# A third PSUM bank for the attention outputs of the first two chunks, with their output projection moved into chunk 2

## The chip, the cores and the metric

One Trainium2 chip, all 8 cores. Each core runs the same program on its own batch element (batch 8), with no traffic between cores. The metric is the device time of the slowest core in microseconds; lower is better. Traces and rows below are of the slowest core of the profiled execution, core 4, unless another is named. Engines: PE is TensorE, DVE is VectorE, ACT is ScalarE, POOL is GpSimd, SP issues DMAs. PSUM has 8 banks here, `PS[0]` to `PS[7]`, each 128 partitions of 512 float32.

## The reference, cut to what matters

One decoder layer: an RMS norm, one input projection, two token mixers side by side (a gated linear recurrence, and sparse attention with three branches), and one output projection into the residual stream. The change touches the attention and the output projection alone.

```python
# per head: three branches with ALiBi, each a masked softmax times V
o_c = softmax(q @ kc.T) @ vc            # compressed blocks (127 keys)
imp = p_c @ overlap                     # -> score -> top 8 of 32 blocks, per KV group
o_s = softmax(q @ k_selected.T) @ v     # selected blocks
o_w = softmax(q @ k_window.T) @ v       # window of 512
o = g[..., 0:1] * o_c + g[..., 1:2] * o_s + g[..., 2:3] * o_w
nsa_out = o * silu(z)
x = x + concatenate([lru_out, nsa_out], -1) @ w_out   # 1024 x 1024
```

8 heads of 64 in 2 KV groups, sequence 2048, model width 1024.

## The kernel before

Everything is written transposed (channels on partitions, tokens along the free axis). After the norm, the input projection and the recurrence, the attention runs over four chunks c of 512 query tokens (loop `for c in range(4)`). A chunk is a list of units, one score tile each: a unit is a score matmul into `PS[r]`, r in turn 0, 1, 2 (`emit_S`, line 851, with a mask matmul of 128 columns, line 857, on diagonal tiles; lines 843 and 846 for the compressed unit), an exp on ACT into a buffer `PT[r]` (`emit_exp`, lines 867 and 863), and a PV matmul (`emit_PV`, line 934, or 881 for the compressed unit). V carries columns of ones, so the PV matmul leaves the output in partitions of one half of a bank and the row sums in the other half.

First come, for each of the 8 heads, one compressed unit and its window units (4 in chunk 0, 8 later): below this is the w stage, and one head of it a round. Then, for each head, a group of selected-block units (4, 8, 12, 16 in chunks 0 to 3): the s stage. A chunk has 72, 136, 168 or 200 units. The heads of a KV group share the top-k: after the fourth compressed unit of a group, DVE runs the importance and top-k operations (lines 889 to 916), six units later PE transposes the result (line 920), and DVE and POOL copy it into the query's mask rows (lines 923 and 927). The selection is applied as a mask, so the s stage runs over all key tiles.

All units of one head and branch accumulate in one output bank, `PS[3 + o]`, with o alternating between 0 and 1. When a group's last PV matmul has been issued, `epilogue` follows one or two units later: a gate matmul into `PS[5]` (line 747), the reciprocal of the row sums (as Ln and Exp on ACT, lines 750/753 and 757; in the s stage of chunks 2 and 3 as RECIPROCAL on DVE, line 755), a product on DVE of reciprocal and gate (line 758, which reads `PS[5]`), a product on DVE of output and weight (line 763 or 766, the last read of the output bank), a sum on POOL (line 768), and after the last branch the product with the gate path into `catT` (lines 775 to 779).

The output projection of chunk c-1 (`outproj_slots`) is woven into chunk c as filler: at each unit the next slot of the filler is taken. For each of 8 blocks of 128 output channels there are 8 slots with one matmul each (line 798) into `PS[7]`, one slot with the eviction on DVE (line 805, which adds the residual input and is followed by a store), and `gap` = 5 empty slots. The residual block is loaded by a DMA on SP's queue at a block's first slot, into one of two buffers; SP runs through its list in order. Where the filler is used up, and at each unit of chunk 0, a dummy matmul of 256 columns into `PS[7]` is issued instead (line 962, `NDUM`). The projection of the last chunk follows after the loop over banks 0 to 3.

All engines run their own instructions in program order. `Sched` puts semaphore waits in front of an instruction for the data that it reads and for the buffers that it overwrites; for PSUM keys it also orders readers on different engines. So a wait in front of a PE instruction holds everything behind it on PE.

Of the kernel before, what the change touches and what calls it, by code (L numbers as in the profile page):

```python
# [17 lines left out]
NDUM = 256  # L18
# [188 lines left out]
def build(debug=(), stop_after=None, branches=(0, 1, 2)):  # L207
    nc = bass.Bass("TRN2", target_bir_lowering=False)
    es = ExitStack()
    with es:  # L210
# [46 lines left out]
        cb = sb("cbs", [128, 640], BF16)  # L257
        mc = sb("mcs", [128, S], BF16)
# [15 lines left out]
        PS = [ps("ps%d" % i) for i in range(8)]  # L274
# [59 lines left out]
        for kc in range(8):  # L334
            for tg in range(4):
# [3 lines left out]
                      reads=xkeys(kc), writes=(("T1", j),))  # L339
                sc.op("pe", lambda e: e.matmul(PS[tg][:, :], ones, t1, start=(kc == 0), stop=(kc == 7)),  # L340
                      reads=(("T1", j), "cb"), writes=(("ps", tg),))
        for tg in range(4):
            sc.op("act", lambda e: e.activation(rstd[:, tgs(tg)], PS[tg][:, :], AF.Ln, bias=eps_ap, scale=1.0 / D),
                  reads=(("ps", tg), "cf"), writes=(("rstd", tg),))
            sc.op("act", lambda e: e.activation(rstd[:, tgs(tg)], rstd[:, tgs(tg)], AF.Exp, scale=-0.5),  # L345
                  reads=(("rstd", tg),), writes=(("rstd", tg),))
# [388 lines left out]
        rI = small[:, 8:12]  # L735
        m8 = small[:, 16:48]
        gctr = [0]

        def epilogue(h, c, br, o, last_br):
            cols = slice(c * 512, (c + 1) * 512)  # L740
# [2 lines left out]
            Rt_, Wt_, Tm_ = TS[j]  # L743
            P_ = slice(0, 64)
            R_ = slice(64, 128)
            ORS = PS[3 + o]
            sc.op("pe", lambda e: e.matmul(PS[5][:, :], selh_v[:, 3 * h + (0, 2, 1)[br], :], SIG[:, cols], start=True, stop=True),  # L747
                  reads=(("SIG", c), "selh"), writes=("psG",))
            if br == 0 and c == 0:
# [37 lines left out]
        def outproj_slots(tc, banks, gap):  # L787
            tcs = slice(tc * 512, (tc + 1) * 512)
            for cc in range(8):
                i2 = octr[0] % 2  # L790
                bk = banks[octr[0] % len(banks)]
                octr[0] += 1
                for kc in range(8):
                    def mm(kc=kc, cc=cc, i2=i2, bk=bk):
                        if kc == 0:
                            sc.dma("sp", xre[i2], xT[cc * 128:(cc + 1) * 128, tcs], (), (("xre", i2),), "xre%d" % i2)
                        rkeys = (("cat", kc),) if kc < 4 else (("cat", kc, tc),)
                        sc.op("pe", lambda e: e.matmul(PS[bk][:, :], w_outb[:, kc, cc * 128:(cc + 1) * 128],  # L798
                                                       catT[:, kc * S + tc * 512:kc * S + (tc + 1) * 512],
                                                       start=(kc == 0), stop=(kc == 7)),  # L800
                              reads=("w_outb",) + rkeys, writes=(("ps", bk),))
                    yield mm

                def ev(cc=cc, i2=i2, bk=bk):
                    sc.op("dve", lambda e: e.tensor_tensor(ost[i2], PS[bk][:, :], xre[i2], ALU.add),  # L805
                          reads=(("ps", bk), ("xre", i2)), writes=(("ost", i2),))
                    sc.dma("sp", yT[cc * 128:(cc + 1) * 128, tcs], ost[i2], (("ost", i2),), (), "ost%d" % i2)
                yield ev
                for _ in range(gap):
                    yield None  # L810

        for c in range(4):
            cols = slice(c * 512, (c + 1) * 512)
            filler = outproj_slots(c - 1, [7], 5) if c >= 1 else iter(())
            units = []

            def branch_units(kind, br, h):
# [52 lines left out]
            def emit_PV(u, r):  # L870
# [3 lines left out]
                rb = 64 - pb  # L874
                if u["first"]:
                    gctr[0] += 1
                u["o"] = gctr[0] % 2
                o = u["o"]
                ORS = PS[3 + o]
                if u["kind"] == "c":  # L880
                    sc.op("pe", lambda e: e.matmul(ORS[:, :], vctok[0:127, g * 128:(g + 1) * 128], PT[r][0:127, :],
                                                   start=True, stop=True),
# [59 lines left out]
            for i_, u in enumerate(units):  # L942
# [14 lines left out]
                    deferred.remove(d_)  # L957
                emit_PV(u, r)
                act_ = next(filler, "done")
                if act_ == "done" or c == 0:  # L960
                    if NDUM:
                        sc.op("pe", lambda e: e.matmul(PS[7][:, 0:NDUM], ident, mc[:, 0:NDUM], start=True, stop=True),  # L962
                              reads=("cb", "mc"), writes=(("ps", 7),))
                elif act_ is not None:
                    act_()
                if u["last"]:
# [77 lines left out]
```

How the kernel before makes its waits and increments, by code:

```python
    def _deps(self, E, reads, writes):  # L39
        toks = []
        me = E["name"]
        for r in reads:
            t = self.lastw.get(r)
            if t is not None and not (t[2] == "pe" and me == "pe"):
                toks.append(t)
            if is_psum_key(r):
                for t in self.readers.get(r, ()):
                    if t[2] != me:
                        toks.append(t)
        for w in writes:
            t = self.lastw.get(w)
            if t is not None and t[2] != me:
                toks.append(t)
            for t in self.readers.get(w, ()):
                if t[2] != me:
                    toks.append(t)
        need = {}
        for t in toks:
            k = id(t[0])
            if k not in need or need[k][1] < t[1]:
                need[k] = (t[0], t[1])
        for k, (sem, val) in need.items():
            if E["waited"].get(k, 0) < val:
                E["obj"].wait_ge(sem, val)
                E["waited"][k] = val
# [8 lines left out]
    def op(self, eng, fn, reads=(), writes=()):  # L74
        E = self.E[eng]
        self._deps(E, reads, writes)
        ins = fn(E["obj"])
        E["cnt"] += 1
        ins.then_inc(E["sem"], 1)
        self._commit([E["sem"], E["cnt"], eng], reads, writes)
# [24 lines left out]
    def wait_all_dma(self, q, dkeys):  # L105
        E = self.E[q]
        for dk in dkeys:
            ds = self.dsems[dk]
            E["obj"].wait_ge(ds[0], ds[1])
```

## Time and profile before

| | |
|---|---|
| median of 2 runs | 924.82 us (924.76 to 924.88) |
| profiled execution | 929.68 us; span of its slowest core 928.6 us |
| spans of the 8 cores | 914.2 to 928.6 us |
| PE busy (matmul) | 626.5 us, 67% of the span |
| ACT busy | 584.7 us, 63% |
| DVE busy | 480.1 us, 52% |
| POOL busy | 240.4 us, 26% |
| dummy matmuls, line 962 | 240, 67.1 us busy |
| projection matmuls, line 798 | 256 (249 recorded), 96.1 us busy with the records' overlap |
| load of a residual block (256 KB) | median 4.8 us from issue to landing |
| store of an output block (256 KB) | median 4.6 us |

The table's busy times come from one profiled execution, on its slowest core. Matmul records overlap, since the engine is pipelined: a matmul of 512 columns has a record of about 0.38 us at full clock, but the next one starts sooner, so costs are read from start to start. The attention takes from 414.5 us to 880 us of the span, the last projection the rest.

### The profile page before, as it was taken

The page shows a single profiled execution, that of the slowest core. Times are in us where ns is not written, and L with a number is a line of the kernel's source. Part 1 is how long each engine was busy: PE and PEld are TensorE (multiplying, and loading weights), DVE is VectorE, ACT ScalarE, POOL GpSimd, SP SyncE. Part 2 cuts the span into 40 slices and gives each one's busy share as a digit, 9 for nine tenths or more (in the row PEclk, how much of TensorE's full clock was granted, in tenths as well). Part 3 has the DMA queues.
Part 4 walks back from the last instruction along what each step waited for, and adds up shares of the span by engine and source line. Part 5 has one row for each costly group of instructions (what it writes and reads, how often), then busy time and mean ns, then how long its engine had stood idle before and what let it go on. Part 6 is the DMA issues. An engine that isn't in the chain of part 4 may idle for free.

```text
span 928.6 us, 11959 instructions; the slowest of 8 cores (914.2 to 928.6 us)
## 1 busy us (share of the span) xinstructions
PE 626.5 (67%) x3284; PEld 300.6 (32%) x3345; DVE 480.1 (52%) x739; ACT 584.7 (63%) x1048; POOL 240.4 (26%) x213
## 2 busy tenths in 40 slices
PE   0334576666635677996577678877699876899670
PEld 0001222222223232443344343444345433345320
DVE  0048668685953555115655654245567565465411
ACT  1450667675635566447778777987789677789500
POOL 1004243333412700001256213432124312123300
PEclk9999887878677999998889998999999989999965
DMA  9937000000330200014001122112130022210043
GB/s 225 295 72 102 1 0 1 0 0 2 46 46 0 45 14 1 1 25 79 1 1 24 24 46 57 36 24 47 23 69 23 2 45 46 47 46 1 1 82 89
DMA packets 19855, 39.19 MB, mean 42 GB/s; under 512 B 2194, under 2 KB 8722, under 8 KB 18510
## 3 DMA queue, kind: packets, MB, share of 16 engines
q1 hardware_dynamic: 11502, 28.07, 12.3%
q0 software_dynamic: 8288, 10.34, 7.8%
q8 instruction: 30, 0.49, 0.2%
q14 instruction: 35, 0.29, 0.1%
HBM read 40.36 MB, written 8.39 MB: 52 GB/s over the span
## 4 chain that ended last, share of the span: by engine, by line
PE 47%; DVE 19%; ACT 14%; issue 10%; DMA 8%; POOL 1%; SPq 1%; DVEq 1%; ACTq 0%; POOLq 0%
PE ps L663 11%; PE ps L934 10%; PE ps L851 9%; DMA A<-xT 7%; PE ps L798 5%; DVE A L758 3%; PE ps L962 3%; DVE A L495 2%; ACT A L753 2%; PE ps L857 2%; DVE siluz L542 2%; DVE A L408 2%; DVE A L349 2%; ACT A L757 2%; PE ps L747 1%
## 5 line engine op out<-in xcount | busy, mean ns | idle before, releaser
L867 ACT ACTIVATE A<-ps 128x512 bf16<-128x512 f32 (+3 forms) x544 | 249.7, 494 | 54.8 <-PE ps L857 28.5
L934 PE MATMUL ps<-A,vtok 128*128 128x512 bf16 (+3 forms) x521 | 179.5, 345 | 75.5 <-DVE small L889 58.5
L663 PE MATMUL ps<-A 128*128 128x512 bf16 (+1 forms) x720 | 194.3, 425 | 50.1 <-DMA A<-w_in 22.3
L851 PE MATMUL ps<-A 101*128 101x512 bf16 (+3 forms) x544 | 186.6, 346 | 1.8 <-ACT A L867 0.9
L768 POOL TENSOR_TENSOR A<-A 64x512 f32<-64x512 f32 x64 | 80.6, 1259 | 285.6 <-DVE small L889 168.6
L663 PEld LDWEIGHTS ps<-A 128*128 128x128 bf16 (+1 forms) x736 | 76.2, 107 | 161.4 <-issue 101.0
L758 DVE TENSOR_TENSOR A<-A,ps 64x512 f32<-64x512 f32 x96 | 66.2, 690 | 118.1 <-ACT A L757 84.3
L798 PE MATMUL ps<-catT,A 128*128 128x512 bf16 x249 | 96.1, 427 | 14.0 <-POOL catT L779 6.9
L934 PEld LDWEIGHTS ps<-A,vtok 128*128 128x128 bf16 x544 | 55.2, 102 | 139.5 <-issue 114.5
L857 PE MATMUL ps<-cbs 128*128 128x128 bf16 x352 | 80.9, 230 | 0.0
L755 DVE RECIPROCAL A<-ps 64x512 f32<-64x512 f32 x16 | 53.8, 3361 | 39.1 <-PE ps L962 29.2
L962 PE MATMUL ps<-mcs,cbs 128*128 128x256 bf16 x240 | 67.1, 280 | 4.0 <-issue 1.9
L851 PEld LDWEIGHTS ps<-A 101*128 101x128 bf16 x544 | 54.8, 101 | 37.3 <-issue 7.0
L757 ACT ACTIVATE A<-A 64x512 f32<-64x512 f32 x80 | 50.1, 626 | 7.6 <-ACT A L753 0.4
L495 DVE SCALAR_TENSOR_TENSOR A<-ps,vecs,T 64x512 bf16<-64x512 f32 x48 | 36.0, 749 | 31.1 <-ACT T L492 28.8
L349 DVE SCALAR_TENSOR_TENSOR A<-A,vecs 128x512 bf16<-128x512 f32 x32 | 21.6, 743 | 58.5 <-ACT A L345 58.0
L805 DVE TENSOR_TENSOR A<-ps,A 128x512 f32<-128x512 f32 x32 | 21.9, 685 | 57.7 <-DMA A<-xT 31.5
L766 DVE TENSOR_TENSOR A<-ps,A 64x512 f32<-64x512 f32 x64 | 43.7, 683 | 11.0 <-DVE A L758 10.0
L408 DVE SCALAR_TENSOR_TENSOR A<-A,vecs 128x512 f32<-128x512 f32 (+3 forms) x48 | 44.2, 921 | 6.1 <-DVE A L403 1.0
L436 POOL TENSOR_TENSOR A<-A 128x512 f32<-128x512 f32 x16 | 23.2, 1449 | 91.1 <-ACT A L434 91.1
L753 ACT ACTIVATE A<-ps 64x512 f32<-64x512 f32 x72 | 42.6, 592 | 5.0 <-PE ps L962 1.5
L857 PEld LDWEIGHTS ps<-cbs 128*128 128x128 bf16 x352 | 36.7, 104 | 27.8 <-issue 7.4
(120 smaller groups left out, 846.2 us busy)
## 6 DMA issues: line engine op xcount, KB each, us to landing
A<-xT SPq DMA_DIRECT2D x8, 1024.0 KB, 35.0
A<-xT SPq DMA_DIRECT2D x32, 256.0 KB, 4.8
yT<-A SPq DMA_DIRECT2D x32, 256.0 KB, 4.6
A<-w_in POOLq DMA_DIRECT2D x5, 1024.0 KB, 10.6
A<-w_out POOLq DMA_DIRECT2D x1, 2048.0 KB, 18.1
catT<-w1k POOLq DMA_DIRECT2D x1, 1024.0 KB, 22.5
catT<-w1v POOLq DMA_DIRECT2D x1, 1024.0 KB, 31.0
selhs<-selh SPq DMA_DIRECT2D x1, 768.0 KB, 9.6
```

Source lines behind the costliest of these rows:

```text
L408: sc.op("dve", lambda e, sh=sh, k=k, l2=l2: e.scalar_tensor_tensor(B[1][:, l2:hi], B[0][:, l2 - sh:hi - sh], cw(k), B[1][:, l2:hi], ALU.mu ...
L663: sc.op("pe", lambda e, kc=kc: e.matmul(PS[pi][0:ncols, :], wv[:, kc, off:off + ncols], xb[kc][:, tg * 512:(tg + 1) * 512], start=(kc == 0 ...
L753: sc.op("act", lambda e: e.activation(Rt_[R_, :], ORS[R_, :], AF.Ln), reads=(("ors", o, 1),), writes=(("Rt", j),))
L757: sc.op("act", lambda e: e.activation(Rt_[R_, :], Rt_[R_, :], AF.Exp, scale=-1.0), reads=(("Rt", j),), writes=(("Rt", j),))
L758: sc.op("dve", lambda e: e.tensor_tensor(Wt_[P_, :], Rt_[R_, :], PS[5][R_, :], ALU.mult), reads=(("Rt", j), "psG"), writes=(("Wt", j),))
L768: sc.op("pool", lambda e: e.tensor_tensor(acc[h][P_, :], acc[h][P_, :], Tm_[P_, :], ALU.add), reads=(("acc", h), ("Tm", j)), writes=(("acc ...
L798: sc.op("pe", lambda e: e.matmul(PS[bk][:, :], w_outb[:, kc, cc * 128:(cc + 1) * 128], catT[:, kc * S + tc * 512:kc * S + (tc + 1) * 512], ...
L851: sc.op("pe", lambda e: e.matmul(PS[r][:, qlo:qhi], Kt[ki][0:101, kt * 128:(kt + 1) * 128], Qh[h][0:101, c * 512 + qlo:c * 512 + qhi], sta ...
L857: sc.op("pe", lambda e: e.matmul(PS[r][:, mlo:mlo + 128], ident, msk, start=False, stop=True), reads=("cb",), writes=(("ps", r),))
L867: sc.op("act", lambda e: e.activation(PT[r][:, qlo:qhi], PS[r][:, qlo:qhi], AF.Exp, scale=0.125), reads=(("ps", r),), writes=(("PT", r),))
L934: sc.op("pe", lambda e: e.matmul(ORS[:, qlo:qhi], vtok[:, vb:vb + 128], PT[r][:, qlo:qhi], start=u["first"], stop=u["last"], skip_group_ch ...
L962: sc.op("pe", lambda e: e.matmul(PS[7][:, 0:NDUM], ident, mc[:, 0:NDUM], start=True, stop=True), reads=("cb", "mc"), writes=(("ps", 7),))
```

## The change

In chunks 0 and 1 the output banks rotate over three, banks 3, 4 and 7, in place of two (`NORS`, `ORSB`). To free bank 7 there, these chunks have no filler and no dummy matmuls. The projections of chunks 0 and 1 both run in chunk 2, one after the other, in bank 7, with one empty slot behind each eviction in place of five. Chunk 3 has the projection of chunk 2 with five empty slots as before, and the tail is as before. The dependency keys of bank 7 become those of the third output buffer, for the projection, its eviction and the dummies.

```diff
--- before.py
+++ after.py
@@ -735,6 +735,8 @@
         rI = small[:, 8:12]
         m8 = small[:, 16:48]
         gctr = [0]
+        ORSB = [3, 4, 7]
+        NORS = [2]
 
         def epilogue(h, c, br, o, last_br):
             cols = slice(c * 512, (c + 1) * 512)
@@ -743,7 +745,7 @@
             Rt_, Wt_, Tm_ = TS[j]
             P_ = slice(0, 64)
             R_ = slice(64, 128)
-            ORS = PS[3 + o]
+            ORS = PS[ORSB[o]]
             sc.op("pe", lambda e: e.matmul(PS[5][:, :], selh_v[:, 3 * h + (0, 2, 1)[br], :], SIG[:, cols], start=True, stop=True),
                   reads=(("SIG", c), "selh"), writes=("psG",))
             if br == 0 and c == 0:
@@ -790,6 +792,7 @@
                 i2 = octr[0] % 2
                 bk = banks[octr[0] % len(banks)]
                 octr[0] += 1
+                bkeys = (("ors", 2, 0), ("ors", 2, 1)) if bk == 7 else (("ps", bk),)
                 for kc in range(8):
                     def mm(kc=kc, cc=cc, i2=i2, bk=bk):
                         if kc == 0:
@@ -798,12 +801,12 @@
                         sc.op("pe", lambda e: e.matmul(PS[bk][:, :], w_outb[:, kc, cc * 128:(cc + 1) * 128],
                                                        catT[:, kc * S + tc * 512:kc * S + (tc + 1) * 512],
                                                        start=(kc == 0), stop=(kc == 7)),
-                              reads=("w_outb",) + rkeys, writes=(("ps", bk),))
+                              reads=("w_outb",) + rkeys, writes=bkeys)
                     yield mm
 
                 def ev(cc=cc, i2=i2, bk=bk):
                     sc.op("dve", lambda e: e.tensor_tensor(ost[i2], PS[bk][:, :], xre[i2], ALU.add),
-                          reads=(("ps", bk), ("xre", i2)), writes=(("ost", i2),))
+                          reads=bkeys + (("xre", i2),), writes=(("ost", i2),))
                     sc.dma("sp", yT[cc * 128:(cc + 1) * 128, tcs], ost[i2], (("ost", i2),), (), "ost%d" % i2)
                 yield ev
                 for _ in range(gap):
@@ -811,7 +814,18 @@
 
         for c in range(4):
             cols = slice(c * 512, (c + 1) * 512)
-            filler = outproj_slots(c - 1, [7], 5) if c >= 1 else iter(())
+            NORS[0] = 3 if c < 2 else 2
+            if c < 2:
+                filler = iter(())
+            elif c == 2:
+                def two_():
+                    for a_ in outproj_slots(0, [7], 1):
+                        yield a_
+                    for a_ in outproj_slots(1, [7], 1):
+                        yield a_
+                filler = two_()
+            else:
+                filler = outproj_slots(2, [7], 5)
             units = []
 
             def branch_units(kind, br, h):
@@ -874,9 +888,9 @@
                 rb = 64 - pb
                 if u["first"]:
                     gctr[0] += 1
-                u["o"] = gctr[0] % 2
+                u["o"] = gctr[0] % NORS[0]
                 o = u["o"]
-                ORS = PS[3 + o]
+                ORS = PS[ORSB[o]]
                 if u["kind"] == "c":
                     sc.op("pe", lambda e: e.matmul(ORS[:, :], vctok[0:127, g * 128:(g + 1) * 128], PT[r][0:127, :],
                                                    start=True, stop=True),
@@ -957,10 +971,10 @@
                     deferred.remove(d_)
                 emit_PV(u, r)
                 act_ = next(filler, "done")
-                if act_ == "done" or c == 0:
-                    if NDUM:
+                if act_ == "done" or c < 2:
+                    if NDUM and c >= 2:
                         sc.op("pe", lambda e: e.matmul(PS[7][:, 0:NDUM], ident, mc[:, 0:NDUM], start=True, stop=True),
-                              reads=("cb", "mc"), writes=(("ps", 7),))
+                              reads=("cb", "mc"), writes=(("ors", 2, 0), ("ors", 2, 1)))
                 elif act_ is not None:
                     act_()
                 if u["last"]:
```

## Rows read from the trace of the kernel before

**Rows 1.** Busy time by stage: window, engines' busy us, granted PE clock, DMA share, GB/s.

```profile
414.50:470.00 55.50, 32.93 (x214) 19.14 (x217) 33.84 (x86) 40.00 (x76) 10.50 (x10) 0.86 0.27 43
470.00:494.80 24.80, 19.40 (x130) 11.56 (x132) 11.19 (x19) 19.64 (x43) 18.19 (x19) 0.89 0.01 1
494.80:561.00 66.20, 47.38 (x301) 25.91 (x307) 38.20 (x93) 50.65 (x104) 16.99 (x16) 0.90 0.19 33
561.00:606.00 45.00, 37.65 (x212) 18.78 (x214) 14.83 (x25) 40.06 (x80) 20.22 (x20) 0.96 0.21 48
...
672.00:729.00 57.00, 54.41 (x306) 28.22 (x312) 39.76 (x34) 50.15 (x98) 19.68 (x20) 0.97 0.17 38
```

**Rows 2.** Waits, w stages of chunks 0 and 1: us in total, times, longest.

```profile
PE ps L934 <- DVE small L889: 10.9, 6, 2.2
...
PE ps L934 <- DVE small L889: 15.0, 7, 2.3
```

**Rows 3.** Timeline, one round in chunk 1's w stage: start, duration, instruction, idle before.

```profile
511.16 0.60 ACT L863 ACTIVATE A<-ps 127x512 bf16<-127x512 f32 x1 [0.54 <-PE ps L846]
...
513.26 0.69 DVE L758 TENSOR_TENSOR A<-A,ps 64x512 f32<-64x512 f32 x1 [4.14 <-ACT A L757]
...
514.95 0.22 PE L934 MATMUL ps<-A,vtok 128*128 128x128 bf16 x1 [2.03 <-DVE small L889]
...
515.66 0.70 DVE L899 TENSOR_TENSOR impacc<-impacc,impt 128x128 f32<-128x128 f32 x1
...
516.92 0.38 PE L934 MATMUL ps<-A,vtok 128*128 128x512 bf16 x1
...
517.80 0.67 DVE L805 TENSOR_TENSOR A<-ps,A 128x512 f32<-128x512 f32 x1
517.81 0.32 PE L934 MATMUL ps<-A,vtok 128*128 128x384 bf16 x1
...
518.67 0.60 ACT L863 ACTIVATE A<-ps 127x512 bf16<-127x512 f32 x1 [0.48 <-PE ps L846]
```

**Rows 4.** Chunk 0's w stage: compressed exps on the timeline, one slice by stage view.

```profile
427.37 0.60 ACT L863 ACTIVATE A<-ps 127x512 bf16<-127x512 f32 x1 [1.54 <-PE ps L846]
...
434.33 0.60 ACT L863 ACTIVATE A<-ps 127x512 bf16<-127x512 f32 x1 [1.54 <-PE ps L846]
...
455.14 0.60 ACT L863 ACTIVATE A<-ps 127x512 bf16<-127x512 f32 x1 [0.48 <-PE ps L846]
...
460.55 0.60 ACT L863 ACTIVATE A<-ps 127x512 bf16<-127x512 f32 x1 [0.48 <-PE ps L846]
...
430.00:435.00 5.00, 3.60 (x16) 2.09 (x17) 3.70 (x8) 3.11 (x7) 1.26 (x1) 0.66 0.02 5
```

**Rows 5.** Timeline of ACT in chunk 1's s stage: epilogue Exps of neighbouring groups.

```profile
586.54 0.63 ACT L757 ACTIVATE A<-A 64x512 f32<-64x512 f32 x1
...
591.72 0.63 ACT L757 ACTIVATE A<-A 64x512 f32<-64x512 f32 x1
```

**Rows 6.** Timeline of PE in chunk 2's s stage: dummy, score and PV matmul.

```profile
705.17 0.27 PE L962 MATMUL ps<-mcs,cbs 128*128 128x256 bf16 x1
...
705.28 0.38 PE L851 MATMUL ps<-A 101*128 101x512 bf16 x1
...
705.50 0.38 PE L934 MATMUL ps<-A,vtok 128*128 128x512 bf16 x1
```

**Rows 7.** Timeline of DVE in chunk 3's s stage: an eviction behind an epilogue.

```profile
811.15 3.36 DVE L755 RECIPROCAL A<-ps 64x512 f32<-64x512 f32 x1 [4.11 <-PE ps L934]
...
816.08 0.67 DVE L805 TENSOR_TENSOR A<-ps,A 128x512 f32<-128x512 f32 x1
```

**Rows 8.** Timeline, end of chunk 2's w stage: an eviction behind a top-k.

```profile
664.64 0.60 ACT L863 ACTIVATE A<-ps 127x512 bf16<-127x512 f32 x1 [0.54 <-PE ps L846]
...
672.35 0.69 DVE L805 TENSOR_TENSOR A<-ps,A 128x512 f32<-128x512 f32 x1
...
673.18 0.38 PE L798 MATMUL ps<-catT,A 128*128 128x512 bf16 x1
```

## The prediction

> **What bounds the kernel now.** I first cut the attention part of the slowest core into its stages, because the shares of the whole span average stages with different limits [rows 1]. Each chunk c has two stages: eight rounds of one compressed unit and its window units (w stage), then eight groups of selected-block units (s stage). In both stages of chunk 0, and in the w stage of chunk 1, no engine is full: PE is busy 33 of 55, 19 of 25 and 47 of 66 us, ACT 40, 20 and 51. These stages are held by waits. In the s stage of chunk 1 ACT leads (40 of 45). In the s stage of chunk 2 PE is busy 54.4 of 57 us, so each nanosecond that PE gets there lengthens it. That is where the change puts work.
>
> Then the waits: PE stood 10.9 us in chunk 0 and 15.0 in chunk 1 ahead of line 934 [rows 2]. The row names L889 on DVE; by the code the wait is for the read of L766, just ahead of it on DVE, which frees the output bank of the group before last. One round of chunk 1 shows it [rows 3]: the compressed exp starts at 511.16, L758 of the previous window group at 513.26, L766 right behind it, and only at 514.95, after 2.03 us, does PE start the first window unit. The round takes 7.51 us (511.16 to 518.67).
>
> **Third bank in chunks 0 and 1.** A window group then needs the bank of the compressed group before it, long free, so the 2.03 us wait goes. What is late next: the gate matmul of line 747, behind it on PE, still waits until L758 has read bank 5 (513.26 + 0.69 = 513.95). PE is therefore released about 1.0 us earlier in such a round, not 2.03. ACT needs some of that: in this round it stood 0.48 us ahead of the next compressed exp, and stood twice more for about 0.2 us behind the late PE. I take 0.75 us for an ordinary round.
>
> **No projection and no dummies in chunks 0 and 1.** Units are 72, 136, 168 and 200. Of 240 dummies (the table above), 72 stood in chunk 0, 24 in chunk 1, 56 in chunk 2, 88 in chunk 3; 8 and 88 are left in chunks 2 and 3. 64 projection matmuls leave chunk 1. A dummy moves the next PE start by 0.11 us (705.17 to 705.28), a score matmul of 512 columns by 0.22 (705.28 to 705.50) [rows 6]; a projection matmul has that width, so I take 0.22. In ACT-led stages this only shortens the path from one exp to the third after it.
> - Chunk 1, s stage: its average group is 45.0/8 = 5.6 us. One group that by its place ran nearly without filler took 5.18 us (586.54 to 591.72 [rows 5]). 0.4 x 7 = -2.5 us (bounds -1 and -4).
> - Chunk 1, w stage: eight rounds at 0.75 us, and about 1 us more in total from filler and from rounds that now run at a low clock: -7 us (bounds -3 and -10).
> - Chunk 0, w stage: a round at full clock is 5.41 us, with 0.48 us of ACT idle in it; a round with the granted clock at 0.66 in its slice is 6.96 [rows 4]. Removing five dummies and the wait is worth 0.25 in the first kind, up to 1.2 in the second. But nothing then fills PE's holes, and the slice at 0.66 shows what a low clock costs here: 1.5 us a round. I take -2.5 (bounds +3 and -5).
> - Chunk 0, s stage: ACT is busy 19.6 of 24.8 us, so at most 5 us could go; POOL (18.2) is next. -1 (bounds +1 and -2).
>
> Sum of the gains: -13 us (bounds 0 and -21).
>
> **The projection of chunks 0 and 1 inside chunk 2.** Sixteen groups of ten slots (eight matmuls, eviction, one empty) fill 160 of 168 units; before there were eight groups of fourteen slots, then 56 dummies.
> - PE work, s stage: about 70 projection matmuls in place of 23, and 8 dummies in place of 56: 47 x 0.22 - 48 x 0.11 = +5 us on an engine that was already full.
> - PE work, w stage: 58 in place of 41, 17 x 0.22 = 3.7 us. Those ahead of line 934's wait, which stays in chunk 2, are free: +2 us (bounds 0 and 3.7).
> - The new wait: all sixteen groups write bank 7, and the first matmul of a group must wait for the DVE eviction (L805) of the group before. It had six slots for that, now two. PE runs in order, so score, PV and gate matmuls queue behind it, and ACT has only two units of lead. DVE also runs in order, so L805 waits behind whatever DVE was given first. Two things make it late. In an s stage of chunk 2 it is the reciprocal: from L755's start to the end of L805 behind the epilogue are 816.08 + 0.67 - 811.15 = 5.6 us [rows 7]. In a w stage it is the top-k: L805 at 672.35, 7.7 us after the compressed exp, and PE's next group at 673.18, although it had six slots [rows 8].
>
> These can be placed, since the slots are fixed: evictions sit at units 8, 18, ... 158 of chunk 2, and the next group starts two units on. In the s stage a group's epilogue stands two units after its last PV. With 0.65 us per full unit (three steps of 0.22: score, PV, projection), a group d units behind the epilogue's unit reaches its next first matmul (4 + d) x 0.65 + 0.2 us after the last PV; DVE lets it go at about 6.05 (5.6 from rows 7, and 0.45 estimated for the landing of that PV and two signals). For the evictions at 88, 98, 138, 148 and 158, d is 3, 1, 5, 3 and 1: PE stands 1.3, 2.6, 0, 1.3 and 2.6 us. The others find DVE free. Sum +8.
>
> In the w stage I use the round of rows 3. Eviction 18 runs after L899 (ends 516.36) and lets PE go at about 517.2. PE's slot is one unit past 514.95, at about 515.8: 1.35 us. Evictions 38, 48 and 58 run where L805 stands in that round (517.80 to 518.47); their next groups' slots stand behind the PVs of the fourth, fifth and sixth unit after the compressed one (516.92 for the fourth, 517.81 for the sixth), at about 517.1, 517.5 and 518.0: 1.4, 1.0 and 0.6. Eviction 28 follows a top-k: PE goes 8.5 us after the compressed exp (673.18 - 664.64 [rows 8]) in place of about 5.35: 3.2. Eviction 68 follows a top-k and an epilogue: about 2.1. Sum 9.65; where a low clock makes PE late anyway it costs less, so +7.5. In all, the stall term of chunk 2 is +15.5 (bounds 0 and 18).
>
> Here the trace speaks through L805: with six slots, most evictions left room, and the one behind a top-k left none [rows 8]. The Trainium skill (Perfetto Trace Analysis, Optimizing Tensor Performance, Matmuls) says that independent matmul groups should rotate through several PSUM banks, so that evicting one overlaps the matmuls of the next. That speaks against sixteen groups in one bank; by the rule the stall term is in the sum, without it the sum below would be -6 us. The trace agrees where it can, in the 673.18 row.
>
> **DMAs.** The input load and the store of each projection block move along with it, on SP's queue. A load is issued right behind the store that waits for the eviction, and takes 4.8 us (the page's median, in the table above); eight matmuls at 0.65 us are 5.2 us. It is on the edge but hidden; if it came late it would hold DVE by some tenths of a us per group (bound +3). Chunk 3 and the tail keep their order: zero.
>
> **Sum.** -13 + 5 + 2 + 15.5 = +9.5 us. The profiled execution took 929.7 us (span 928.6 and 1.1 around it), 4.9 above the median of the runs; it becomes 939, and the median 924.8 becomes **934 us**.
>
> **Rival 1: a net gain.** The evictions mostly find DVE idle, as they must if PE and DVE settle into a step in which L805 comes ahead of the reciprocal. Then chunk 2 costs 7 us of PE work, and the gains reach -16: 916 us. For it: the quoted waits of 26 us are real and regular. Against it: the slots are fixed and two of them are short. Chance 0.2.
>
> **Rival 2: slower by more than 2%: the clock.** Without filler, PE stands in longer holes in chunks 0 and 1, and its granted clock (2.4 or 1.2 GHz) stays low in most rounds. Price: 1.5 us a round at the low clock [rows 4] in some ten rounds cancels the -13, and the 3 us stalls in chunk 2 lower it there too. The net is then +20 to +28, about 949 us. It decides once the chunk 0 stages have a granted clock well under 0.86 and 0.89 [rows 1]. The Trainium skill (TensorE: Matmul & The Clock Gate, A second HAM failure mode: psum-queue depth-cycling) describes a kernel whose PE idles shortly between groups as it cycles banks, so that its clock swings between two levels. No row here shows chunk 0 without dummies. Chance 0.2.
>
> **Rival 3: it doesn't do what it says.** The wait moves whole to the gate matmul, ACT was the limit, and the evictions half hide: 927 us. Chance 0.05.
>
> **Chances.** The forecast has 0.55, with its own range 925 to 943. A change under about 2% (18.5 us) can't be told from none here. Slower than that needs all stalls or rival 2: 0.2. Faster than that would need every gain at its bound and no stall: 0.02. The range, with rival 1 nearly whole and rival 2 to its middle, is 914 to 950.
>
> **What would show it.** Right: line 934's wait on DVE nearly gone in chunks 0 and 1, a wait of line 747 for L758 in its place; chunk 1 shorter by 7 to 12 us; chunk 2 longer by 15 to 28, with waits of line 798 for L805 of 1 to 3 us in about ten places. Wrong: no such waits at line 798, or a chunk 0 that gets longer at a low granted clock.

## The result, and the profile after

The changed kernel took 937.6 us in the median of 16 runs (928.8 to 945.4), the kernel before 925.9 in the median of 15 runs beside it (921.5 to 931.0). The ratio is 1.011, with a 95% interval of 1.008 to 1.0137: 1.1% slower, against a prediction of +9.2 us on 924.8, or 1.0%. The ratios in this text compare fast runs alone, without those in which one die was slower at a lower granted clock, so they are not the quotients of the medians. The rows of after are of its slowest core, core 2, unless another is named; its profiled execution took 934.6 us, with a span of 933.6. After the diff, line 747 is L749, 755 is L757, 758 is L760, 766 is L768, 798 is L801, 805 is L808, 846 is L860, 851 is L865, 863 is L877, 867 is L881, 889 is L903, 916 is L930, 934 is L948 and 962 is L976.

First the stages, in the columns of [rows 1]: the w and s stages of chunks 0, 1 and 2.

```profile
417.00:461.50 44.50, 26.77 (x162) 13.68 (x164) 29.64 (x72) 36.06 (x69) 9.67 (x10) 0.83 0.34 54
461.50:488.50 27.00, 17.52 (x105) 9.20 (x105) 15.30 (x34) 22.91 (x51) 18.78 (x19) 0.84 0.00 1
488.50:549.50 61.00, 42.48 (x259) 22.19 (x263) 34.67 (x88) 48.46 (x104) 17.17 (x17) 0.86 0.00 1
549.50:592.50 43.00, 31.26 (x172) 14.70 (x176) 13.29 (x23) 38.91 (x81) 20.58 (x21) 1.00 0.00 1
592.50:671.50 79.00, 54.23 (x315) 28.63 (x319) 39.71 (x96) 51.25 (x105) 14.62 (x14) 0.85 0.12 41
671.50:745.50 74.00, 64.14 (x303) 30.08 (x310) 41.15 (x36) 49.98 (x97) 21.64 (x21) 0.89 0.23 72
```

Windows on one core are cut, so for sums I measured all eight cores of a profiled execution by the same marks (a chunk starts at its first compressed exp, its s stage at that stage's first PV matmul) and took the median over the cores, for each column by itself. In us; "experiments" are told below:

| | w0 | s0 | w1 | s1 | w2 | s2 | w3 | s3 | chunk 0 | 1 | 2 | 3 | rest |
|---|---|---|---|---|---|---|---|---|---|---|---|---|---|
| before | 52.2 | 25.1 | 66.8 | 45.3 | 67.0 | 55.9 | 68.4 | 72.1 | 77.7 | 112.2 | 122.9 | 140.5 | 51.0 |
| after | 44.7 | 26.9 | 61.0 | 42.9 | 78.2 | 72.3 | 68.5 | 72.2 | 71.7 | 103.6 | 150.4 | 140.7 | 45.1 |
| no_wait | 44.6 | 27.1 | 60.6 | 43.0 | 67.8 | 60.5 | 69.5 | 72.1 | 71.7 | 103.5 | 129.2 | 141.7 | 48.8 |
| shift4 | 44.7 | 27.1 | 60.5 | 43.1 | 71.0 | 66.1 | 72.0 | 72.3 | 71.7 | 103.5 | 137.2 | 144.2 | 50.0 |
| ev_act | 44.6 | 27.1 | 60.4 | 43.0 | 72.1 | 66.8 | 72.5 | 72.2 | 71.8 | 103.3 | 138.9 | 144.7 | 49.1 |
| two_banks | 52.0 | 25.0 | 63.5 | 42.5 | 77.7 | 74.1 | 68.7 | 72.2 | 77.1 | 106.0 | 151.8 | 140.9 | 46.5 |
| c0_only | 44.7 | 26.8 | 68.5 | 45.3 | 67.1 | 55.9 | 68.4 | 72.1 | 71.6 | 113.5 | 123.0 | 140.5 | 46.8 |
| carry5 | 44.6 | 27.1 | 60.7 | 42.9 | 65.2 | 57.7 | 70.0 | 73.9 | 71.6 | 103.5 | 122.8 | 143.9 | 50.4 |
| carry5_nodum | 44.7 | 26.9 | 60.5 | 43.1 | 65.1 | 57.6 | 71.5 | 72.3 | 71.6 | 103.5 | 122.8 | 143.8 | 45.6 |

Chunk 0 became 6.0 us shorter, chunk 1 8.6, and chunk 2 27.5 longer; chunk 3 stayed. That is +13.1 us. The rest after the loop was 5.9 shorter in this execution (on that see the last section), which leaves +7.2; the ratio of all runs gives 925.9 x 0.0109 = +10.1, with an interval of +7.4 to +12.7.

Then the waits, as in [rows 2]: three rows for the w stage of chunk 0, one for that of chunk 1, one for the w and two for the s stage of chunk 2.

```profile
PE ps L948 <- DVE A L760: 5.2, 5, 1.4
PE ps L948 <- ACT A L881: 4.1, 5, 0.9
PE ps L749 <- DVE A L760: 3.8, 4, 2.8
...
PE ps L948 <- ACT A L881: 12.9, 15, 1.3
...
PE ps L801 <- DVE A L808: 5.9, 3, 3.5
...
PE ps L801 <- DVE A L808: 5.7, 3, 2.8
PE ps L976 <- DVE A L808: 2.8, 1, 2.8
```

The wait of the window PV for L889 (now L903), 10.9 and 15.0 us in [rows 2], no longer stands in these two stages. In both chunks waits for the window exps on ACT have come in its place. In chunk 0 the first row names L760 instead, but one of its five places shows that it is the exp:

```profile
423.94 0.60 ACT L881 ACTIVATE A<-ps 128x512 bf16<-128x512 f32 x1
424.08 0.69 DVE L760 TENSOR_TENSOR A<-A,ps 64x512 f32<-64x512 f32 x1 [1.01 <-ACT A L759]
424.78 0.38 PE L948 MATMUL ps<-A,vtok 128*128 128x512 bf16 x1 [1.35 <-DVE A L760]
```

The PV starts 0.25 us behind the end of its exp, as the first window PVs of chunk 1 do, where the row names ACT; it starts only 0.01 us behind the end of L760, where the gate matmuls that do wait for L760 start 0.15 behind it (432.94 and 433.09 below). All five places have these two distances. The gate matmul's own wait in chunk 0 is 3.8 us, 2.8 of it at one place, behind a top-k; the kernel before had one such wait there too:

```profile
PE ps L747 <- DVE A L758: 2.4, 1, 2.4
```

In chunk 2 the projection's first matmul waits for its eviction.

Three stretches of the timeline show the rounds. In chunk 0, answering [rows 4] and [rows 3]:

```profile
431.84 0.60 ACT L877 ACTIVATE A<-ps 127x512 bf16<-127x512 f32 x1
432.25 0.69 DVE L760 TENSOR_TENSOR A<-A,ps 64x512 f32<-64x512 f32 x1
433.09 0.38 PE L749 MATMUL ps<-SIG,selhs 128*128 128x512 bf16 x1 [0.33 <-DVE A L760]
436.89 0.60 ACT L877 ACTIVATE A<-ps 127x512 bf16<-127x512 f32 x1
440.62 0.59 PE L749 MATMUL ps<-SIG,selhs 128*128 128x512 bf16 x1 [2.82 <-DVE A L760]
```

From compressed exp to compressed exp the round takes 5.05 us, against 5.41 and 6.96 in [rows 4]. In chunk 2's s stage, an eviction behind an epilogue, answering [rows 7]:

```profile
690.05 3.36 DVE L757 RECIPROCAL A<-ps 64x512 f32<-64x512 f32 x1 [3.20 <-PE ps L948]
691.30 0.38 PE L801 MATMUL ps<-catT,A 128*128 128x512 bf16 x1
693.58 0.69 DVE L760 TENSOR_TENSOR A<-A,ps 64x512 f32<-64x512 f32 x1 [0.17 <-DVE A L757]
694.44 0.68 DVE L768 TENSOR_TENSOR A<-ps,A 64x512 f32<-64x512 f32 x1 [0.17 <-DVE A L760]
695.05 0.67 DVE L808 TENSOR_TENSOR A<-ps,A 128x512 f32<-128x512 f32 x1
695.87 0.59 PE L801 MATMUL ps<-catT,A 128*128 128x512 bf16 x1 [2.76 <-DVE A L808]
```

The last matmul of a block starts at 691.30, DVE has been in a reciprocal since 690.05, three more operations follow it, the third of them the eviction, and PE stands 2.76 us. In the w stage, behind a top-k, answering [rows 8]:

```profile
620.81 0.60 ACT L877 ACTIVATE A<-ps 127x512 bf16<-127x512 f32 x1 [0.86 <-PE ps L860]
621.97 0.38 PE L801 MATMUL ps<-catT,A 128*128 128x512 bf16 x1
628.27 0.23 DVE L930 TENSOR_SCALAR selt<-impt 128x128 bf16<-128x128 f32 x1
628.51 0.69 DVE L808 TENSOR_TENSOR A<-ps,A 128x512 f32<-128x512 f32 x1
629.35 0.59 PE L801 MATMUL ps<-catT,A 128*128 128x512 bf16 x1 [3.50 <-DVE A L808]
```

The last matmul starts 1.2 us after the compressed exp, the eviction 6.5 us later, behind the last operation of the top-k, and the next block 8.54 us after the compressed exp; the prediction had taken 8.5.

### The profile page after: what moved, and what is told of

The parts are those of the page before. It is cut to its first block, busy times and chain, and to the rows that moved or that the text cites. A ratio compares the mean times of both kernels' runs of the same rounds, so it can differ in the third digit from the quotient of the medians.

```text
span 933.6 us, 11666 instructions; the slowest of 8 cores (921.9 to 933.6 us)
## 1 busy us (share of the span) xinstructions
PE 620.4 (66%) x3142; PEld 289.3 (31%) x3201; DVE 480.9 (52%) x739; ACT 581.2 (62%) x1048; POOL 239.7 (26%) x213
## 4 chain that ended last, share of the span: by engine, by line
PE 44%; DVE 20%; ACT 15%; issue 11%; DMA 8%; SPq 1%; DVEq 1%; POOL 1%; ACTq 0%; POOLq 0%
PE ps L948 11%; PE ps L663 10%; PE ps L865 8%; DMA A<-xT 7%; PE ps L801 4%; DVE A L757 3%; DVE A L760 2%; ACT A L881 2%; PE ps L871 2%; DVE A L408 2%; DVE siluz L542 2%; DVE A L349 2%; PE ps L749 2%; DVE A L495 2%; ACT A L755 1%
## 5 line engine op out<-in xcount | busy, mean ns | idle before, releaser
L881 ACT ACTIVATE A<-ps 128x512 bf16<-128x512 f32 (+3 forms) x544 | 246.3, 494 | 73.4 <-PE ps L871 40.2
L948 PE MATMUL ps<-A,vtok 128*128 128x512 bf16 (+3 forms) x526 | 184.4, 351 | 72.3 <-ACT A L881 32.7
L663 PE MATMUL ps<-A 128*128 128x512 bf16 (+1 forms) x720 | 192.2, 421 | 51.8 <-DVE A L349 19.5
L865 PE MATMUL ps<-A 101*128 101x512 bf16 (+3 forms) x544 | 188.6, 352 | 5.7 <-ACT A L881 2.6
L760 DVE TENSOR_TENSOR A<-A,ps 64x512 f32<-64x512 f32 x96 | 66.2, 690 | 120.1 <-ACT A L759 105.8
L801 PE MATMUL ps<-catT,A 128*128 128x512 bf16 x245 | 93.1, 422 | 21.2 <-DVE A L808 13.7
L948 PEld LDWEIGHTS ps<-A,vtok 128*128 128x128 bf16 x544 | 56.1, 103 | 145.6 <-issue 119.1
L871 PE MATMUL ps<-cbs 128*128 128x128 bf16 x352 | 82.8, 236 | 0.0
L757 DVE RECIPROCAL A<-ps 64x512 f32<-64x512 f32 x16 | 53.8, 3360 | 47.5 <-PE ps L948 25.3
L865 PEld LDWEIGHTS ps<-A 101*128 101x128 bf16 x544 | 55.4, 102 | 31.6 <-issue 8.6
L768 DVE TENSOR_TENSOR A<-ps,A 64x512 f32<-64x512 f32 x64 | 43.7, 683 | 11.0 <-DVE A L760 9.7
L871 PEld LDWEIGHTS ps<-cbs 128*128 128x128 bf16 x352 | 37.6, 107 | 32.9 <-issue 10.8
L808 DVE TENSOR_TENSOR A<-ps,A 128x512 f32<-128x512 f32 x32 | 21.9, 684 | 48.7 <-DMA A<-xT 23.6
L415 PE MATMUL ps<-A,wab 128*128 128x512 bf16 x16 | 7.7, 481 | 57.6 <-ACT A L413 57.6
## 6 DMA issues: line engine op xcount, KB each, us to landing
A<-w_out POOLq DMA_DIRECT2D x1, 2048.0 KB, 19.3
selhs<-selh SPq DMA_DIRECT2D x1, 768.0 KB, 10.8
```

The costliest lines, as they stand in the source:

```text
L663: sc.op("pe", lambda e, kc=kc: e.matmul(PS[pi][0:ncols, :], wv[:, kc, off:off + ncols], xb[kc][:, tg * 512:(tg + 1) * 512], start=(kc == 0 ...
L757: sc.op("dve", lambda e: e.reciprocal(Rt_[R_, :], ORS[R_, :]), reads=(("ors", o, 1),), writes=(("Rt", j),))
L760: sc.op("dve", lambda e: e.tensor_tensor(Wt_[P_, :], Rt_[R_, :], PS[5][R_, :], ALU.mult), reads=(("Rt", j), "psG"), writes=(("Wt", j),))
L865: sc.op("pe", lambda e: e.matmul(PS[r][:, qlo:qhi], Kt[ki][0:101, kt * 128:(kt + 1) * 128], Qh[h][0:101, c * 512 + qlo:c * 512 + qhi], sta ...
L871: sc.op("pe", lambda e: e.matmul(PS[r][:, mlo:mlo + 128], ident, msk, start=False, stop=True), reads=("cb",), writes=(("ps", r),))
L881: sc.op("act", lambda e: e.activation(PT[r][:, qlo:qhi], PS[r][:, qlo:qhi], AF.Exp, scale=0.125), reads=(("ps", r),), writes=(("PT", r),))
```

## The experiments

The theory: the gains of chunks 0 and 1 are real, and chunk 2 gives them back through the wait of each projection group for the eviction of the one before, in one bank with two slots between. Rivals: chunk 2 is longer because of PE's extra matmuls alone, or the clock does it; and the gain comes from the removed filler, not from the bank.

**The wait alone (no_wait).** In chunk 2 the eviction reads the residual block twice in place of the bank, so nothing on DVE holds bank 7. The projections of chunks 0 and 1 are missing from this kernel's output; the matmuls, loads and stores are all there.

```diff
-  sc.op("dve", lambda e: e.tensor_tensor(ost[i2], PS[bk][:, :], xre[i2], ALU.add),
-        reads=bkeys + (("xre", i2),), writes=(("ost", i2),))
+  if tc < 2:
+      sc.op("dve", lambda e: e.tensor_tensor(ost[i2], xre[i2], xre[i2], ALU.add),
+            reads=(("xre", i2),), writes=(("ost", i2),))
...
```

> The changed kernel, but the sixteen evictions of chunk 2 add the residual block to itself in place of bank 7, so that the next group of projection matmuls waits for nobody; matmuls, DVE operations, loads and stores stay (the projections of chunks 0 and 1 are left out of the output). Theory (the waits for the evictions make chunk 2 long): chunk 2, 147 to 153 us in the changed kernel, falls by 15 to 20 us to about 131, and the time to 0.99 of before. Rival (it is the matmul work, the loads and DVE's extra operations): chunk 2 changes by less than 4 us, the time stays at 1.01.

922.0 us, ratio to the kernel before 0.993 (0.989 to 0.997). Chunk 2 went from 150.4 to 129.2 us, 21.2 less where 15 to 20 were expected, and no wait of the projection is left in it. The edit also takes away DVE's own wait ahead of an eviction for the last matmul of its block, 11.7 us of idle DVE on core 0 in chunk 2. Windows of chunk 2's w and s stages on core 0, first of after:

```profile
593.40:670.20 76.80, 53.64 (x319) 28.18 (x320) 40.37 (x99) 50.11 (x103) 13.54 (x13) 0.87 0.12 42
670.20:740.50 70.30, 60.74 (x316) 28.55 (x314) 41.22 (x34) 49.84 (x98) 21.64 (x21) 0.98 0.24 76
```

and of no_wait:

```profile
591.40:658.20 66.80, 48.73 (x320) 26.39 (x320) 39.08 (x95) 50.22 (x105) 14.43 (x14) 0.95 0.15 48
658.20:718.30 60.10, 58.18 (x315) 27.47 (x314) 42.08 (x38) 49.64 (x97) 22.80 (x21) 1.00 0.26 82
```

The same matmuls (319 and 320 recorded, then 316 and 315) take 10.0 and 10.2 us less. The wait therefore costs about 20 us on this core, the extra PE work what is left over before: 60.5 - 55.9 = 4.6 us in the s stage and 0.8 in the w stage. The first rival, matmuls alone, falls. By name, PE's waits for L808 in after's two windows of core 0 (w stage, then s stage) are 15.8 us:

```profile
PE ps L801 <- DVE A L808: 7.5, 5, 3.5
...
PE ps L801 <- DVE A L808: 5.5, 3, 2.8
PE ps L976 <- DVE A L808: 2.8, 1, 2.8
```

Where they stand can be read block by block, as the time from the start of a block's last matmul to the start of the next one in bank 7 (a block's first matmul, or for the sixteenth the dummy), in us on core 0. The last three rows are what the prediction gave as PE's standing, what it is here as after less no_wait, and PE's idle time in after ahead of the next matmul:

| eviction at unit | 8 | 18 | 28 | 38 | 48 | 58 | 68 | 78 | 88 | 98 | 108 | 118 | 128 | 138 | 148 | 158 |
|---|---|---|---|---|---|---|---|---|---|---|---|---|---|---|---|---|
| after | 3.99 | 5.71 | 7.38 | 3.20 | 2.81 | 2.14 | 2.31 | 1.71 | 3.21 | 4.57 | 1.74 | 1.75 | 1.46 | 1.97 | 3.27 | 4.57 |
| no_wait | 3.99 | 4.21 | 3.72 | 1.71 | 1.71 | 2.53 | 2.48 | 1.71 | 1.65 | 1.65 | 1.80 | 2.57 | 1.28 | 1.71 | 1.76 | 1.65 |
| forecast | 0 | 1.35 | 3.2 | 1.4 | 1.0 | 0.6 | 2.1 | 0 | 1.3 | 2.6 | 0 | 0 | 0 | 0 | 1.3 | 2.6 |
| measured | 0 | 1.50 | 3.66 | 1.49 | 1.11 | -0.40 | -0.18 | 0 | 1.56 | 2.93 | -0.06 | -0.81 | 0.18 | 0.26 | 1.50 | 2.93 |
| idle | 0 | 1.33 | 3.49 | 1.33 | 0 | 0.48 | 0.87 | 0 | 1.40 | 2.76 | 0 | 0 | 0.02 | 0.10 | 1.34 | 2.76 |

Measured, these are 7.2 us in the w stage (units 8 to 68) and 8.5 in the s stage, 15.7 of the 20.2. The fifteen gaps between blocks and the one before the dummy leave the time inside the blocks, from first to last matmul, summed over the sixteen: 90.1 against 85.6 us, 4.5 more. That goes with the clock: with the wait the w stage has 0.87 granted and PE is busy 53.64 us, without it 0.95 and 48.73, for the same work.

**The place of the evictions (shift4).** The sequence of chunk 2's slots starts four units later, which moves each eviction against the epilogues and the top-k.

```diff
 def two_():
+    for _ in range(4):
+        yield None
     for a_ in outproj_slots(0, [7], 1):
```

> The changed kernel with four empty slots ahead of the first projection group of chunk 2, so that all sixteen evictions come four units later; the work is the same. Theory (an eviction's wait follows from its place behind a reciprocal or a top-k): by the prediction's placing the s stage waits fall from 8 to about 4 us and the w stage waits from 9.6 to about 5, so chunk 2 is 7 to 8 us shorter and the time about 1.002 of before. Rival (only how much projection is put into chunk 2 counts): no change from 1.011.

931.4 us, ratio 1.005 (1.001 to 1.008), which holds the expected 1.002. Chunk 2 took 137.2 us, 13.2 less than after; on core 0 it went from 147.1 to 136.3, 10.8 less. Both are more than the 7 to 8 that the placing of the prediction gives. The waits by name on core 0 fall from 15.8 to 6.6 us, these two rows for the w and the s stage:

```profile
PE ps L801 <- DVE A L808: 2.1, 3, 0.9
...
PE ps L801 <- DVE A L808: 4.5, 3, 2.8
```

The s stage came out as placed (8.3 to 4.5 us, for 8 to 4); the w stage fell further than placed (7.5 to 2.1, for 9.6 to 5). The rival, only the amount of projection, falls.

Chunk 3's w stage was 3.5 us longer here, and longer in ev_act; in before and no_wait it already differs between the cores of one execution (68.4 to 71.3 and 68.4 to 72.5), so it can't be put down to the edit.

**The engine that evicts (ev_act).** In chunk 2 ACT copies the bank to `ost`, and DVE adds the residual from SBUF afterwards, so the bank doesn't wait for DVE's queue.

```diff
+  if tc < 2:
+      sc.op("act", lambda e: e.activation(ost[i2], PS[bk][:, :], AF.Copy),
+            reads=bkeys, writes=(("ost", i2),))
+      sc.op("dve", lambda e: e.tensor_tensor(ost[i2], ost[i2], xre[i2], ALU.add),
+            reads=(("ost", i2), ("xre", i2)), writes=(("ost", i2),))
...
```

> The changed kernel, but in chunk 2 ACT copies bank 7 to SBUF, which frees the bank, and DVE adds the residual block from there; slots, matmuls and DMAs are the same, ACT has 16 copies of about 0.5 us more, DVE the same number of operations. Theory (the bank is free late because DVE stands in a reciprocal or a top-k): most of the wait goes, chunk 2 comes to 132 to 138 us (127 to 129 with no wait at all, 147 to 153 in the changed kernel), the time to 0.995 to 1.00 of before. Rival (two slots are too short for any engine to free the bank): chunk 2 stays above 145 us, time 1.01.

930.6 us, ratio 1.003 (1.000 to 1.007), a little above the expected 0.995 to 1.00; chunk 2 took 138.9 us, just outside the expected 132 to 138 and well under the rival's 145. A little over half of the 21 us goes, so DVE's queue made the long waits. The gaps are now much alike, 2.2 to 2.7 us in the s stage (1.65 to 1.8 in no_wait at most places), as ACT has work of its own; and the largest wait of PE there is this (core 5):

```profile
PE ps L954 <- ACT A L887: 7.4, 10, 0.9
```

Line 954 is the PV matmul, 887 the exp: the copies stand in the exps' queue, so PE now waits for late exps.

**Filler and dummies removed, two banks kept (two_banks).** Everything of the change but the third bank.

```diff
-            NORS[0] = 3 if c < 2 else 2
+            NORS[0] = 2
```

> The changed kernel with two output banks in all chunks: projection moved, no dummies in chunks 0 and 1, but no third bank. Theory (the bank removes a wait of 2 us a round of which about half is path): the w stages of chunks 0 and 1 are together 6 to 10 us longer than in the changed kernel (44.7 and 61), s stages equal; time about 1.019 of before. Rival (the gain came from taking filler and dummies off PE): w stages within 2 us of the changed kernel's, time 1.011.

948.8 us, ratio 1.022 (1.018 to 1.027). The w stages are 9.8 us longer than in the changed kernel, where 6 to 10 were expected. In chunk 0, where only dummies are gone, 77.1 us against 77.7: on balance the dummies were worth nothing either way. In chunk 1, without projection and dummies, 106.0 against 112.2. So the bank itself is worth 77.1 - 71.7 = 5.4 us in chunk 0 and 106.0 - 103.6 = 2.4 in chunk 1, where the larger part, 6.2, is the filler's removal, as the rival had it. The w stages of this kernel, chunks 0 and 1, core 0:

```profile
417.80:469.80 52.00, 32.72 (x168) 16.38 (x168) 33.85 (x86) 38.69 (x76) 10.52 (x10) 0.69 0.28 45
...
494.80:558.30 63.50, 42.59 (x262) 22.51 (x262) 35.83 (x90) 49.65 (x105) 15.88 (x15) 0.83 0.00 1
```

and the wait for L903 in each, which is as large as in [rows 2]:

```profile
PE ps L948 <- DVE small L903: 10.2, 6, 2.0
...
PE ps L948 <- DVE small L903: 15.1, 7, 2.2
```

In chunk 0 the third bank takes those 10.2 us away, and the chunk gains 5.4. By name as much wait is there again, 9.3 us for ACT on core 2 (0.9 here) and 3.8 for the gate matmul (1.7 here). What the w stage gained shows as faster matmuls instead; this is after on core 0:

```profile
418.40:463.00 44.60, 26.45 (x167) 13.92 (x168) 30.90 (x75) 35.97 (x71) 10.50 (x10) 0.87 0.31 46
```

The same matmuls keep PE busy 26.45 us at 0.87 granted, against 32.72 at 0.69 with two banks, and PE's time without a matmul is nearly the same, 18.2 and 19.3 us. Whether the shorter rounds raised the clock or the clock shortened the rounds wasn't tried. In chunk 1 it takes 15.1 away, 12.9 come back as waits for ACT, and the chunk gains 2.4: ACT is busy 48.5 of 61 us there and is next.

**The bank in chunk 0 alone (c0_only).** Three banks and no dummies in chunk 0; chunks 1 to 3 keep the filler of before, so nothing is deferred.

```diff
-            NORS[0] = 3 if c < 2 else 2
...
+            NORS[0] = 3 if c < 1 else 2
+            filler = outproj_slots(c - 1, [7], 5) if c >= 1 else iter(())
```

> Third bank and no dummies in chunk 0 alone; chunks 1 to 3 as in the kernel before, the projection of chunk 0 in chunk 1 with five empty slots. Theory: nothing is moved, so only the gain of chunk 0 is left, 5 to 6 us (77 to 71.5 us), time 0.993 to 0.995 of before. Rival (a chunk without dummies leaves a low clock to the next): the gain is lost in chunk 1, time 1.00.

921.1 us, ratio 0.996 (0.994 to 0.999). That is a little less than the expected 0.993 to 0.995. Chunk 0 took 71.6 us, the other chunks what they did before, but for chunk 1 with +1.3, in a w stage that differs by 4 us between the cores of before. So most of chunk 0's gain stays, against the rival, and it doesn't need the deferral.

**Three projections at the old spacing (carry5).** The third bank in chunks 0 and 1, and then the projections of chunks 0, 1 and 2 one after the other through chunks 2 and 3, each group with five empty slots as before. 24 groups of 14 slots are 336, and the two chunks have 368 units.

```diff
             elif c == 2:
-                def two_():
...
+                def all_():
+                    for tc_ in range(3):
+                        for a_ in outproj_slots(tc_, [7], 5):
+                            yield a_
+                filler = all_()
-            else:
-                filler = outproj_slots(2, [7], 5)
...
-            for act_ in filler:
-                if act_:
-                    act_()
+            if c == 3:
+                for act_ in filler:
+                    if act_:
+                        act_()
```

> Third bank and empty chunks 0 and 1 as in the changed kernel, but the projections of chunks 0, 1 and 2 run one after the other through chunks 2 and 3 with five empty slots behind each eviction (336 of 368 units). Theory: chunks 0 and 1 keep their 14 us, chunk 2 returns to about 125 us (123 before, and 3 for the dummies that become projection matmuls), chunk 3 within 4 us of its 140: time about 0.99 of before. Rival (the work itself, wherever it stands in chunks 2 and 3, costs as much): 1.00 to 1.01.

915.6 us, ratio 0.986 (0.981 to 0.991), for the expected 0.99: faster than both kernels, and the rival's 1.00 to 1.01 falls. The gains of chunks 0 and 1 stay (-6.1 and -8.7 us), chunk 2 is as before (122.8 against 122.9) and chunk 3 pays 3.4. Its w and s stages of chunks 2 and 3, core 0:

```profile
593.80:659.20 65.40, 47.14 (x303) 25.39 (x304) 38.88 (x95) 49.95 (x105) 13.55 (x13) 0.91 0.12 37
659.20:716.80 57.60, 55.80 (x291) 25.93 (x290) 40.44 (x34) 48.89 (x97) 21.24 (x21) 0.99 0.23 64
716.80:788.30 71.50, 49.81 (x307) 26.05 (x304) 41.38 (x95) 50.64 (x104) 13.97 (x14) 0.90 0.11 38
788.30:862.40 74.10, 72.22 (x378) 33.82 (x377) 40.04 (x34) 66.13 (x129) 21.66 (x21) 0.98 0.23 54
```

The s stage of chunk 2 is full of PE work again (55.8 of 57.6 us), not of waits; the largest wait for L808 in it is 0.7 us, once. The same spread with two banks wasn't run, so the bank's part of this gain is known only from two_banks (5.4 and 2.4 us).

**The same without dummies (carry5_nodum).** `NDUM` is 0 in place of 256, which leaves out the dummies at the end of chunk 3.

> As carry5, but without the 32 dummy matmuls that were left at the end of chunk 3. Theory (PE is full in that stage): 32 x 0.11 = 3.5 us less in the s stage of chunk 3, 74 to about 71 us, time about 0.983 of before. Rival (the dummies hold the clock up there): s stage as long as with them or longer, time 0.986 or more.

914.6 us, ratio 0.988 (0.984 to 0.992). The s stage of chunk 3 fell by 1.6 us (73.9 to 72.3), less than half of what was expected, and the total can't be told from carry5: inconclusive.

## Why the prediction was right, and where its terms were off

The sign, the size and the mechanism held: gains in chunks 0 and 1, given back and more in chunk 2 by a wait of the projection for its own eviction. That the size came so near is in part luck: chunk 0 gained 2.5 us more than forecast, chunk 1 0.9 less, chunk 2 lost 5.0 more (27.5 for 22.5), and the code after the loop, which the change leaves alone, was 5.9 shorter in this execution. By its steps:

- **Third bank, chunk 1.** Half right. The wait for L903 went. But the prediction let it move to the gate matmul and took six of its seven w stage us from the bank; the gate's wait isn't among that stage's waits, ACT took its place, and the bank was worth 2.4 us over the chunk. The filler's removal, taken at 2.5 in the s stage and about 1 in the w stage, measured 2.8 and 3.3. The two errors cancel by luck: -9.5 forecast, -8.6 measured.
- **Third bank and dummies, chunk 0.** Mis-sized: -3.5 for both stages, measured -6.0. It allowed for a price of the missing dummies through the clock. The clock did fall without them (0.69 in two_banks against 0.86 in [rows 1]), yet the chunk took 77.1 and 77.7 us; and with the third bank all rounds but the one of the top-k take 5.0 to 5.6 us on core 2, where the one at the low clock took 6.96 [rows 4]. The w stage alone gained 7.5, but its edge moves: with a bank free, the first PV of the s stage goes earlier, and s0 grows by 1.8. Only the sum is fair.
- **PE work in chunk 2.** +7 forecast, 5.4 measured (no_wait against before; 6.3 by the chunk's own medians): 4.6 in the s stage for +5, 0.8 in the w stage for +2.
- **The stall in chunk 2.** The placing held, eviction by eviction (the table under no_wait). In the s stage PE is idle 1.40, 2.76, 0.10, 1.34 and 2.76 us at the five named places, for 1.3, 2.6, 0, 1.3 and 2.6; from the last PV of the group before to the next block it takes 6.09 to 6.15 us, for 6.05. In the w stage the idle time is 7.5 us for +7.5, but not place by place: 18, 28 and 38 are as named, 48 and 68 are less, and on cores 3, 5 and 6 unit 68 has 1.2 to 1.3. An eviction that finds DVE free starts 0.55 to 0.62 us behind the start of the last matmul, takes 0.69, and lets the next matmul go 0.15 later; that fits into the 1.65 us that PE's pace gives it. What the step lacked is the slower PE between the waits: 4.5 us on core 0, and on the four slowest cores more. There the s stage took 74.3 us, on the other four 70.3, with the same idle times at its evictions; core 2, of the first kind, had 0.89 granted, core 0 of the second 0.98. So the term of +15.5 (bounds 0 to 18) measured 20.2 us on core 0, 21.2 in the median of the cores, which is above its bounds: 15.7 to 15.9 as it was worked out, and a rest that the sum puts at nothing, though rival 2 names what stalls do to the clock there. The rest goes with the lower clock, which is argued from the windows and wasn't tried by itself.
- **The Trainium skill** (Perfetto Trace Analysis, Optimizing Tensor Performance, Matmuls) says that independent matmul groups should rotate through several banks. The trace agrees, at 21.2 us for sixteen groups in one bank. But carry5 shows that another bank isn't needed: with five empty slots the one bank costs nothing that shows in chunk 2.
- **DMAs, chunk 3.** Zero as taken: chunk 3 is 140.7 against 140.5. Ahead of no eviction in chunk 2 does the trace name a residual load.
- **The rivals.** A net gain of 916 us fell with the ratio's interval; it would have come with evictions that find DVE idle, and no_wait, where PE never waits for them, gave 0.993 (0.989 to 0.997), which holds the 0.990 of 916 us: its price fits, and its condition failed. The clock rival fell in its own place: chunk 0 had 0.83 and 0.84 granted, a little under the 0.86 and 0.89 of before [rows 1] where it asked for well under, and was shorter. In two_banks it was well under, 0.69, and the w stage was no longer than before; but the dummies' own work is gone there too, so the price of the clock alone isn't shown by it. Its second half, that stalls in chunk 2 lower the clock, holds (0.95 to 0.87). The Trainium skill (TensorE: Matmul & The Clock Gate, A second HAM failure mode: psum-queue depth-cycling) describes such a swing where PE idles shortly between groups; the windows of core 0 agree with it, 0.87 and 0.98 with the waits, 0.95 and 1.00 without. The third rival, at 927 us, had ACT as the next limit in chunks 0 and 1 right, but the evictions don't hide.
- **What would show it.** Line 749's wait for L760 stands in chunk 0 only, 3.8 us in four places, where line 747 had 2.4 in one before; chunk 1 is shorter by 8.6 (7 to 12 named), chunk 2 longer by 27.5 (15 to 28 named). Waits for L808 of 1 to 3 us were named in about ten places. By name the rows have six at L801 and one at the dummy on core 2, 14.4 us in all and 3.5 at most, and nine on core 0, 15.8 in all; the gaps against no_wait show eight places above 1 us.

## What to carry to other kernels

Where groups share one bank, lay out for each group what the evicting engine has in its queue at that place, and compare with the slots that the group leaves: that gave each stall here within 0.5 us at the eight places where it was long. Work that is deferred to free a buffer should be spread over all the room behind it: the same deferral cost 27.5 us in one chunk and 3.3 over two. And where a wait is removed, price it by what is next in that stage, which was ACT here, in both chunks, and not the gate matmul that also stood behind the wait.

## What the runs showed of the hardware

Dummy matmuls in a stage that waits bought nothing on balance here: w0 took 52.2 us with them and 52.0 without (medians of the cores), at 0.81 and 0.69 granted on core 0. That doesn't make the clock free in this stage, since the dummies' own work went with it. In one execution of the kernel before, cores 0 and 3 differ in it by 3.1 us, for the same work:

```profile
417.00:469.90 52.90, 35.74 (x208) 19.98 (x208) 33.86 (x86) 38.69 (x75) 10.51 (x10) 0.81 0.27 41
...
413.77:463.57 49.80, 30.87 (x209) 17.65 (x210) 33.86 (x86) 38.61 (x75) 10.53 (x10) 0.90 0.25 40
```

DVE and ACT are equally busy in both, PE is 4.9 us busier at 0.81 than at 0.90. With the third bank the stage hardly follows the clock: the eight cores of after took 44.7 to 45.3 us in it, at 0.77 to 0.87 granted.

The rest after the loop took 43.5 to 57.1 us, over the cores and executions, for the same code. In it DVE waits for the 256 KB residual loads, 23.6 us on core 2 of after and 31.5 on core 4 of before. Their median from issue to landing over the whole span was 4.8 us before and, in the page's list of DMA issues of after, 3.1:

```profile
A<-xT SPq DMA_DIRECT2D x32, 256.0 KB, 3.1
```

It was 3.1 in c0_only, 3.5 in no_wait and 4.6 in carry5, so it doesn't follow the change, and it doesn't order the table's last column (4.3 went with 45.6, 3.1 with 46.8). What makes it differ wasn't tried and stays open; so does the reason why chunk 3's w stage takes 68.4 us on some cores and about 72 on others of one execution.
